# Feed-forward up products: eight 512-wide products, then eight 256-wide, with the halves added outside

## What was changed

The high and the low part of the normed input now lie side by side in one tensor. For each block of 128 features of an up unit TensorE runs eight matmuls of high weights by both parts (2 x 256 columns) over a whole bank, and then eight of low weights by the high part over its first half. So each block has a bank of its own, four for a group, and every group uses the same four. ScalarE copies the second half of each bank into `up_half`, VectorE adds that to the first half, and the product with the inverse norms follows as an operation of its own in SBUF. In the order of ScalarE and VectorE the split of the group's second weight unit comes after these steps. The last group of each stage keeps the old products. In the part of the diff that is left out, a `Fill` counts two fills of a bank for each round of the loop, and the semaphores `up_ready` and `half_ready` are made.

```diff
@@ -125,7 +125,8 @@
     wlow = [at(f"wlow{s}", [P, UNIT], R) for s in range(RING)]
     x = at("x", [P, TT, D])
     xs = at("xs", [P, TT, D])
-    xn_high, xn_low = at("xn_high", [P, KT, T], R), at("xn_low", [P, KT, T], R)
+    xn = at("xn", [P, 2, KT, T], R)
+    xn_high, xn_low = xn[:, 0, :, :], xn[:, 1, :, :]
     y_at = place[0]
     y_high, y_low = at("y_high", [P, KT, T], R), at("y_low", [P, KT, T], R)
     xT = at("xT", [P, KT, T], offset=y_at)
...
@@ -209,6 +210,7 @@
     mem_spread = at("mem_spread", [P, T])
     end2 = place[0]
     row_gain = at("row_gain", [P, D], offset=ground + 6 * UNIT)
+    up_half = at("up_half", [P, 4, T], offset=ground + 8 * UNIT)
     assert max(end0, end1, end2) <= nc.sbuf_usable_end, (end0, end1, end2, nc.sbuf_usable_end)
 
 
...
@@ -489,20 +491,35 @@
             base = FIRST["ffn", l]
             acc = []
 
-            def up(u, i, g, parity, a_or_b):
-                bank = 2 * parity + a_or_b
-                f, o = fill(("up", l, g, a_or_b), bank, i)
-                fetched(u, i, 6)
+            def up(u, i, g, a_or_b):
+
+                wh, wl = w_views(u, 256)
+                for j in range(2):
+                    f, o = fill(("up", l, g, a_or_b, j), 2 * a_or_b + j, i, 2)
+                    if j == 0:
+                        fetched(u, i, 6)
+                    for k in range(KT):
+                        if i is None:
+                            normed(j, k)
+                        pe.matmul(o[:, :].rearrange("p (h t) -> p h t", h=2), wh[:, k, j * P:(j + 1) * P], xn[:, :, k, :],
+                                  start=k == 0, stop=False)
+                    for k in range(KT):
+                        last = pe.matmul(o[:, 0:T], wl[:, k, j * P:(j + 1) * P], xn_high[:, k, :], start=False, stop=k == KT - 1)
+                    last.then_inc(bank_full[f.bank], 1)
+                USED[u] = (bank_full[f.bank], f.before + 1, 2)
+
+            def up_narrow(u, g, a_or_b):
+
+                f, o = fill(("up", l, g, a_or_b), 2 * a_or_b)
+                fetched(u)
                 wh, wl = w_views(u, 256)
                 for j in range(2):
                     for k in range(KT):
-                        if i is None:
-                            normed(j, k)
                         last = split3(o[:, j * T:(j + 1) * T], wh[:, k, j * P:(j + 1) * P],
                                       wl[:, k, j * P:(j + 1) * P], xn_high[:, k, :], xn_low[:, k, :],
                                       k == 0, k == KT - 1)
-                last.then_inc(bank_full[bank], 1)
-                USED[u] = (bank_full[bank], f.before + 1, 1)
+                last.then_inc(bank_full[f.bank], 1)
+                USED[u] = (bank_full[f.bank], f.now, 0)
 
             def down(u, i, g, parity, first, final):
                 pe.wait_ge(gate_ready, GROUPS * l + g + 1 if i is None else i * 2 + (GROUPS * l + g + 1))
...
@@ -527,27 +544,27 @@
                     last.then_inc(down_used, 1)
                     USED[u] = (down_used, (GROUPS - 1) * l + g + 1, 2)
 
-            up(base, None, 0, 0, 0)
+            up(base, None, 0, 0)
             spread_rstd(n)
-            up(base + 1, None, 0, 0, 1)
-
-            up(base + 2, None, 1, 1, 0)
-            up(base + 3, None, 1, 1, 1)
+            up(base + 1, None, 0, 1)
+
+            up(base + 2, None, 1, 0)
+            up(base + 3, None, 1, 1)
             for b in range(4, 8):
                 acc.append(fill((("down", l), (b - 4) // 2, b % 2), b)[1])
             down(base + 4, None, 0, 0, True, False)
             with pe.Fori(0, PAIRS) as i:
                 for j in range(2):
                     u = base + 5 + 3 * j
-                    up(u, i, 2 + j, j, 0)
-                    up(u + 1, i, 2 + j, j, 1)
+                    up(u, i, 2 + j, 0)
+                    up(u + 1, i, 2 + j, 1)
                     down(u + 2, i, 1 + j, 1 - j, False, False)
             for b in range(4):
-                filled[b] += PAIRS - 1
+                filled[b] += 2 * (PAIRS - 1)
             g = GROUPS - 1
             u = base + 3 * g - 1
-            up(u, None, g, 0, 0)
-            up(u + 1, None, g, 0, 1)
+            up_narrow(u, g, 0)
+            up_narrow(u + 1, g, 1)
             down(u + 2, None, g - 1, 1, False, False)
             down(u + 3, None, g, 0, False, True)
             if after is not None:
...
@@ -1096,19 +1113,23 @@
 
                 a = base + 3 * g - 1 if g else base
                 high(a + 3, i)
+                for part in range(2) if g < GROUPS - 1 else ():
+                    for j in range(2):
+                        f = FILLS["up", l, g, part, j].of(i)
+                        act.wait_ge(bank_full[f.bank], f.now)
+                        act.activation(up_half[:, 2 * part + j, :], psum[f.bank][:, T:2 * T], ACT.Copy).then_inc(half_ready, 1)
                 if g < GROUPS - 1:
                     high(a + 4, i)
-                fa, fb = FILLS["up", l, g, 0].of(i), FILLS["up", l, g, 1].of(i)
                 n = GROUPS * l + g + 1
-                act.wait_ge(bank_empty[fa.bank], fa.now)
+                act.wait_ge(up_ready, 2 * n - 1 if i is None else i * 4 + (2 * n - 1))
 
                 if n > 1:
                     act.wait_ge(gate_ready, n - 1 if i is None else i * 2 + (n - 1))
                 if l < 2:
 
-                    for part, f, src, dst in ((0, fa, up_a, conv_a), (1, fb, up_b, conv_b2)):
+                    for part, src, dst in ((0, up_a, conv_a), (1, up_b, conv_b2)):
                         if part:
-                            act.wait_ge(bank_empty[f.bank], f.now)
+                            act.wait_ge(up_ready, 2 * n if i is None else i * 4 + 2 * n)
                         for j in range(2):
                             c = part * FT + 2 * g + j
                             at_ = lambda tap: (conv[:, l, tap, c:c + 1] if i is None else
...
@@ -1549,20 +1570,32 @@
             def group(g, i=None):
                 a = base + 3 * g - 1 if g else base
                 low(a + 3, i)
-                if g < GROUPS - 1:
-                    low(a + 4, i)
-                fa, fb = FILLS["up", l, g, 0].of(i), FILLS["up", l, g, 1].of(i)
                 n = GROUPS * l + g + 1
                 if g == 0:
                     emptied(("rstd", n_))
-                for f, dst in ((fa, up_a), (fb, up_b)):
-                    dve.wait_ge(bank_full[f.bank], f.now)
-                    o = psum[f.bank][:, :].rearrange("p (j t) -> p j t", j=2)
-                    dve.tensor_tensor(dst[:, :, :], o, r, ALU.mult).then_inc(bank_empty[f.bank], 1)
+                for part, dst in ((0, up_a), (1, up_b)):
+                    if g == GROUPS - 1:
+                        o, empty = full(("up", l, g, part))
+                        dve.tensor_tensor(dst[:, :, :], o[:, :].rearrange("p (j t) -> p j t", j=2), r, ALU.mult).then_inc(empty, 1)
+                        emptied(("up", l, g, part))
+                        dve.nop().then_inc(up_ready, 1)
+                        continue
+                    for j in range(2):
+                        f = FILLS["up", l, g, part, j].of(i)
+                        m = 4 * (GROUPS - 1) * l + 4 * g + 2 * part + j + 1
+                        dve.wait_ge(half_ready, m if i is None else i * 8 + m)
+                        dve.tensor_tensor(dst[:, j, :], psum[f.bank][:, 0:T], up_half[:, 2 * part + j, :],
+                                          ALU.add).then_inc(bank_empty[f.bank], 1)
+                    for j in range(2):
+                        f = FILLS["up", l, g, part, j].of(i)
+                        dve.wait_ge(bank_empty[f.bank], f.now)
+                    dve.tensor_tensor(dst[:, :, :], dst[:, :, :], r, ALU.mult).then_inc(up_ready, 1)
+                if g < GROUPS - 1:
+                    low(a + 4, i)
                 if l < 2:
                     for tap in (1, 0):
                         shift = 2 - tap
-                        for part, f, src, dst in ((0, fa, up_a, conv_a), (1, fb, up_b, conv_b2)):
+                        for part, src, dst in ((0, up_a, conv_a), (1, up_b, conv_b2)):
                             if tap == 1:
                                 m = 2 * (GROUPS * l + g) + part + 1
                                 dve.wait_ge(conv_ready, m if i is None else i * 4 + m)
```

More of the change, by code:

```diff
@@ L88, with __init__ @@
 class Fill:
-    def __init__(self, bank, before, i=None):
-        self.bank, self.before, self.i = bank, before, i
+    def __init__(self, bank, before, i=None, step=1):
+        self.bank, self.before, self.i, self.step = bank, before, i, step
     def of(self, i):
-        return Fill(self.bank, self.before, i)
+        return Fill(self.bank, self.before, i, self.step)
     @property
     def earlier(self):
-        return self.before if self.i is None else self.before + self.i
+        return self.before if self.i is None else self.i * self.step + self.before
     @property
     def now(self):
```

(12 more changed lines are left out.)

## The program it belongs to

```python
# stages 0 and 1 (ffn_w_up; a causal depthwise convolution of width 3 ahead of the gate)
up = rms_norm(h, g) @ w_up                       # 256 x 1024 by 1024 x 5632
a, b = split(conv3(up) + conv_b)
h = h + (silu(a) * b) @ w_down
# stages 2 and 3
gu = rms_norm_2(h, norm_ffn[i]) @ w_gate_up[i]
h = h + (jax.nn.silu(gu[..., :D_FF_2]) * gu[..., D_FF_2:]) @ w_down[i]
```

## Where the time went without the edit

| what | before |
|---|---|
| median of 3 runs | 1364.88 us |
| profiled execution | 1365.07 us, span 1363.0 us |
| TensorE busy | 1308.3 us (96%) |
| VectorE busy | 910.5 us (67%) |
| ScalarE busy | 696.3 us (51%) |
| 430 to 680 us: TensorE / VectorE / ScalarE busy | 244.51 / 192.04 / 138.94 of 250 us |
| granted TensorE clock, whole span | 0.993 |
| chain that ended last | TensorE 85%, VectorE 7%, ScalarE 5% |

### Profiler output for the unedited kernel

The page is one execution under the profiler, slowest core; times in us unless marked ns, Lnnn a source line. Parts: engine busy times, 40 slices in busy tenths (PEclk is TensorE's granted clock), DMA queues, the critical chain, the costliest instruction groups (busy, mean ns, idle before and its releaser), DMA issues.

```text
span 1363.0 us, 23442 instructions
## 1 busy us (share of the span) xinstructions
PE 1308.3 (96%) x9508; PEld 1212.4 (89%) x9508; DVE 910.5 (67%) x1247; ACT 696.3 (51%) x925; POOL 17.8 (1%) x34
## 2 busy tenths in 40 slices
PE   6999999999889999999999999999999999999997
PEld 6898799999789998899989887999998887899996
DVE  3786587777678876877786655655556654555555
ACT  5464554444768565644446654733335544533332
POOL 2000000000000001000000000000000000000000
PEclk9999999999989999999999999999999999999999
DMA  8643455555443347455545333455554434455550
GB/s 280 204 139 118 150 166 177 186 186 188 148 150 102 119 132 255 154 185 185 185 159 180 116 135 124 153 192 191 185 189 157 143 133 139 158 188 186 186 188 36
DMA packets 168920, 223.12 MB, mean 164 GB/s; under 512 B 5240, under 2 KB 150784, under 8 KB 168720
## 3 DMA queue, kind: packets, MB, share of 16 engines
q1 hardware_dynamic: 166624, 216.44, 48.1%
q0 software_dynamic: 1936, 5.54, 1.3%
q10 hardware_dynamic: 288, 0.12, 0.0%
HBM read 221.02 MB, written 1.06 MB: 163 GB/s over the span
## 4 chain that ended last, share of the span: by engine, by line
PE 85%; DVE 7%; ACT 5%; issue 2%; DMA 1%; DVEq 0%; SPq 0%; ACTq 0%
PE bank L379 26%; PE bank L380 25%; PE bank L381 25%; DVE wlow L1457 3%; ACT whigh L1035 2%; PE bank L798 2%; PE bank L568 1%; PE bank L608 1%; PE bank L594 1%; DVE conv_b L1573 1%; PE bank L453 1%; DMA raw<-in_ikiw 1%; PE bank L672 0%; ACT conv_a L1116 0%; DVE x L1539 0%
## 5 line engine op out<-in xcount | busy, mean ns | idle before, releaser
L1457 DVE TENSOR_TENSOR wlow<-raw,whigh 128x2048 fp32r<-128x2048 f32 (+1 forms) x203 | 460.8, 2280 | 221.1 <-ACT whigh L1035 221.0
L1035 ACT ACTIVATE whigh<-raw 128x2048 fp32r<-128x2048 f32 (+1 forms) x203 | 384.2, 1903 | 338.0 <-PE bank L381 336.8
L379 PE MATMUL bank<-xn_high,whigh 128*128 128x256 f32 x1928 | 551.3, 286 | 5.3 <-DVE wlow L1457 2.9
L380 PE MATMUL bank<-xn_low,whigh 128*128 128x256 f32 x1928 | 546.5, 283 | 0.0
L381 PE MATMUL bank<-xn_high,wlow 128*128 128x256 f32 x1928 | 546.3, 283 | 0.0
L379 PEld LDWEIGHTS bank<-xn_high,whigh 128*128 128x128 f32 x1928 | 370.7, 192 | 12.4 <-issue 5.0
L380 PEld LDWEIGHTS bank<-xn_low,whigh 128*128 128x128 f32 x1928 | 370.8, 192 | 1.3
L381 PEld LDWEIGHTS bank<-xn_high,wlow 128*128 128x128 f32 x1928 | 370.6, 192 | 0.0
L379 PE MATMUL bank<-whigh,g_high 128*128 128x512 f32 x352 | 138.1, 392 | 3.6 <-DVE g_low L1590 3.6
L380 PE MATMUL bank<-wlow,g_high 128*128 128x512 f32 x352 | 137.4, 390 | 0.0
L381 PE MATMUL bank<-whigh,g_low 128*128 128x512 f32 x352 | 137.0, 389 | 0.0
(11 more groups left out here) (259 smaller groups left out, 1362.0 us busy)
## 6 DMA issues: line engine op xcount, KB each, us to landing
raw<-in_ffn_w_up SPq DMA_DIRECT2D x44, 1024.0 KB, 5.2
raw<-in_w_gate_up SPq DMA_DIRECT2D x44, 1024.0 KB, 5.1
raw<-in_ffn_w_down SPq DMA_DIRECT2D x22, 1024.0 KB, 5.0
raw<-in_w_down SPq DMA_DIRECT2D x22, 1024.0 KB, 4.9
raw<-in_c_w_in SPq DMA_DIRECT2D x16, 1024.0 KB, 5.5
raw<-in_ab_w_in SPq DMA_DIRECT2D x14, 1024.0 KB, 5.8
raw<-in_w_in_fox SPq DMA_DIRECT2D x10, 1024.0 KB, 5.4
raw<-in_w_in_moba SPq DMA_DIRECT2D x10, 1024.0 KB, 5.1
```

Source lines behind the costliest of these rows:

```text
L379: pe.matmul(o, lh, rh, start=start, stop=False)
L380: pe.matmul(o, lh, rl, start=False, stop=False)
L1035: act.activation(whigh[s][:, 0:w], raw[s][:, 0:w], ACT.Copy).then_inc(w_high, 1)
L1457: dve.tensor_tensor(wlow[s][:, 0:w], raw[s][:, 0:w], whigh[s][:, 0:w].bitcast(F), ALU.subtract).then_inc(w_low, 1)
```

## On the chip

Change in run time: -1.1%.

The changed kernel took 1351.56 us (median of 4 runs, 1348.45 to 1352.58) against 1366.03 us before (median of 4, 1362.6 to 1367.7). The ratio is 0.9893, with a 95% interval of 0.9867 to 0.992: 14.5 us, or 1.1%, faster.

The account below looks back on a forecast made before the run. TensorE was taken to set the pace at 16.9 us a group. About 16.5 us saved in 160 blocks, against 1 to 2 us for late banks, led from 1366.03 us to 1350 us, range 1345 to 1358.

Parts of the forecast that it names:

- The mechanism: Feed-forward stages, TensorE's path: a 512-wide product takes 0.228 us against 0.240 for two narrow ones.
- The wide product was put at 0.228 us: Up blocks: priced from the down unit's 24 products in 5.47 us; at 0.224 us the saving would be 21 us.
- the saving in 160 blocks: Four blocks a group, ten groups, four stages: each block from 2.88 to 2.78 us, about 16.5 us less.
- All ten groups of a stage: Every group of the four stages was taken to save, four blocks each, making the 160 blocks.
- A loss of 1 to 2 us: First groups of a stage, no down unit between: a bank may be emptied a little late, 1 to 2 us in all.
- The risk from late banks: First groups of a stage: banks emptied a little late because no down unit stands between, 1 to 2 us in all.
- a filling of idle time only: VectorE's order: the second weight split moves into the idle hole behind the adds; no separate cost or gain given.
- The copies and adds: Each group: four copies near 0.39 us, four adds at 0.4; VectorE from about 13.4 to 15.1 us, under TensorE's 16.5.
- The way to the other side: First two stages: VectorE's cycle grows to 17.5 us; twenty groups lose 0.6 us each, about 1369 us; slower overall 0.04.

## Afterwards

### Why the prediction was right, and which terms were off

The main cause: TensorE is never idle in the loop of a feed-forward stage, and the change makes its work shorter. A block of 24 products of 256 columns took 2.88 us; one of 8 products of 512 and 8 of 256 takes 2.79 us. Four blocks save 0.37 us a group (16.98 to 16.61 us), and the 32 groups in the loops of the four stages save 11.7 us of the 13.1 us by which the spans of the two profiled executions differ (the medians differ by 14.5 us). With all of the new structure but the wide products made as two narrow ones, the kernel took 1364.8 us, the time before, with 16.98 us a group.

- Forecast 1350 us, in a range from 1345 to 1358; measured 1351.56 us. The mechanism, that a wide product takes less time than two narrow ones by a little and that this lies on the path, held.
- The wide product was put at 0.228 us, the mean of a down unit, and the saving in 160 blocks at 16.5 us. By the forecast's own figures the sum is 160 x (2.88 - 2.784) = 15.4 us: the addition was 1.1 us too large. The price itself was near: 0.384 us a group by it, 0.37 measured. In their blocks eight wide products take 1.84 us (0.230 each) behind narrow ones, and 1.81 us where the block follows the down unit. The saving is a small difference of two near-equal numbers (0.240 - 0.228), so an error of 0.002 us in one of them is a sixth of the gain.
- All ten groups of a stage were counted, and the two ahead of the loop save nothing of their own. The first up unit of each stage takes 6.56 us against 5.96 before. VectorE makes the eight pieces of the normed input there in 3.23 us, and eight wide products in a row would use them up in 1.84 us, so TensorE waits. With wide and narrow products in turn the same unit takes 5.89 us. The forecast had no such term.
- A loss of 1 to 2 us was expected in the first groups of a stage, for banks emptied late. For that reason there is one wait, of 2.56 us in the second stage, and it stands where TensorE waited 2.92 us for a weight split before. The loss that did come, 4 x 0.6 = 2.4 us, is that of the first up units. So the size was about right and the reason was not. In the first stage the first add starts at 174.87 us, ahead of TensorE's start on the reused bank at 175.75. What the forecast counted too much was partly made up by what it did not count: in the first two stages TensorE's waits for the gate and for weights became shorter, which is worth some 2 us. That the forecast came within 1.6 us of the measured time is in part luck.
- The risk from late banks was real: with the second split put back ahead of the adds, TensorE waits 4.72 us at the second group of each stage, its clock falls, and the kernel takes 1379.1 us, slower than before the change. The prediction priced the order of ScalarE and VectorE as a filling of idle time only, and named no cost for having it the other way; it was worth 27.2 us.
- The copies and adds were forecast to be hidden. In the loop they are: with the copies left out and two of VectorE's six operations a group as well, a group takes 16.61 us as with them, and the kernel took 1350.1 us. The add takes 0.42 us (0.4 was estimated) and the copy 0.38 (0.39).
- The way to the other side, VectorE becoming the pace in the stages with the convolution, did not happen. VectorE still waits 0.88 and 0.66 us in a group there, and the gate's last operation starts 9.40 us after the down unit and not 11.50.

How the saving comes about can be read from the distances. In the steady part of a down unit before the change 15 products of 512 columns took 622.19 - 618.79 = 3.40 us, 0.2267 us each; one of 256 took 0.120 us. At a granted clock of 1.00, its level of 2.4 GHz, 512 columns are 0.2133 us and 256 are 0.1067 us, so each product carries 0.013 us beside its columns, at both widths. A group has 32 products fewer, which is 0.43 us by that; it also has three more changes from narrow to wide, each 0.03 us (1.84 against 1.81 us for eight wide products), and 0.37 us are measured. The Trainium skill, in "TensorE: Matmul & The Clock Gate", section "Wait — 56ns, not 53.3ns?", has the same form, a fixed cost for each matmul beside its columns, and puts it at about 2.5 ns; these traces agree with the form and not with the figure, and the measured 0.013 us decides.

When TensorE waited 4.72 us, in the kernel with the split put back, its granted clock fell from 1.00 to 0.50, the level of 1.2 GHz, in the stretch from 180.4 to 184.0 us, and eight wide products behind the wait took 3.58 us where 1.84 is usual. The block cost 2.07 us on top of the wait itself. By the Trainium skill, in "TensorE: Matmul & The Clock Gate", section "Part 1: The HAM clock gate (the "warmup" mystery)", the full clock is given for activity and taken back in idleness; the trace agrees, with the fall behind the wait of 4.72 us.

### What to carry to other kernels

Where TensorE runs without gaps, price a change of product widths by the distance between starts of each width in the same trace, and not by the lengths of the records (0.39 and 0.28 us here, against true distances of 0.227 and 0.120). Then group products of one width: eight and eight kept 0.37 us a group of the 0.43 that 32 saved products of 0.0133 us would give, alternating kept 0.19. But where the operand is still being made, take the products in the order in which its pieces come: in the first up unit of a stage, alternating took 5.89 us and eight and eight 6.56. And when banks are reused sooner, look at the one place in a stage where nothing stands between the two uses: whether one weight split comes ahead of the operations that empty them decided between 1.1% faster and 1.1% slower.

### What the runs showed that was not expected

A product takes longer where the width changes. Eight wide products take 1.84 us behind narrow ones and 1.81 us behind wide ones; in turn with narrow ones a group takes 16.79 us and not 16.61. In a down unit before the change the first six wide products behind narrow ones take 618.79 - 617.40 = 1.39 us, 0.232 each, and the rest 0.2267, so a run of eight hardly gets past its slow start. What makes the wide product behind a narrow one slower is not shown by these runs. The second surprise is the first up unit, which the change made longer and not shorter. The third is the size of a single early wait: 4.72 us of idleness cost 6.8 us.
